# Attention steps of a fused two-layer kernel: exponentials ahead of three copies on ScalarE, the slab's lo part ahead of an output's lo part on VectorE

## What was changed

On ScalarE the exponentials of unit u-2 move from the end of the attention step to its beginning, ahead of the copies of the transposed queries and keys (`qkT`), of the transposed probabilities (`pT`) and of the output's hi part (`ahi`, L535). On VectorE the subtraction that makes the output's lo part (`alo`, L907) leaves the step and becomes `att_lo`; in layer 1, and for the first step of a slab in layer 2 except in slab `S2_OMLA`, it is called after `pre(s + 2)`, the lo part of a weight slab. For the second step of a slab it stays right behind the step, and in the three slabs where `pre` was already later (`late_cut`) the order is as before.

```diff
             def att(step):                                  # ScalarE
                 kind_base = 0 if step < 100 else 100
+                u = unit_of(step - LAG_E) if step - LAG_E >= kind_base else None
+                if u is not None:
+                    e.wait_ge(aM, u + 1)
...
+                        ins = e.activation(pr[:, u % 3, cols], sm[:, u % 2, cols], ACT.Exp,
...
+                    ins.then_inc(aE, 1)
                 u = unit_of(step)
...
-                u = unit_of(step - LAG_E) if step - LAG_E >= kind_base else None
...
             def att(step):                                  # VectorE
-                u, un, ul = (unit_of(step - lag) if step - lag >= kind_base else None
-                             for lag in (LAG_S, LAG_N, LAG_PV))
+                u, un = (unit_of(step - lag) if step - lag >= kind_base else None for lag in (LAG_S, LAG_N))
...
+            def att_lo(step):
+                kind_base = 0 if step < 100 else 100
+                ul = unit_of(step - LAG_PV) if step - LAG_PV >= kind_base else None
                 if ul is not None:
                     e.wait_ge(aH, ul + 1)
...
                     att(step)
                 if early_att(s):
                     pre(s + 2)
+                for step in steps_at(s):
+                    att_lo(step)
...
                 for step in steps[:1]:
                     att(step)
+                    if s == S2_OMLA:
+                        att_lo(step)
                 if early_att(s) and not late_cut(s) and s < S2_OUT - 1:
                     pre(s + 2)
+                for step in steps[:1] if s != S2_OMLA else []:
+                    att_lo(step)
                 for step in steps[1:]:
                     att(step)
+                    att_lo(step)
```

More of the change, by code:

```diff
@@ L510, in att @@
                 kind_base = 0 if step < 100 else 100
+                u = unit_of(step - LAG_E) if step - LAG_E >= kind_base else None
+                if u is not None:
+                    e.wait_ge(aM, u + 1)
+                    if u >= 3:
+                        e.wait_ge(aPT, u - 2)
+                    for h in range(HALVES):
+                        cols = slice(0, P) if h == 0 else slice(P, 3 * P)
+                        if u < 8:
+                            scale = cq[:, 0, h, u:u + 1]
+                        else:
+                            scale = (64 ** -0.5) if u < 16 else MLA_D ** -0.5
+                        ins = e.activation(pr[:, u % 3, cols], sm[:, u % 2, cols], ACT.Exp,
+                                           bias=nb[:, u % 3, h:h + 1], scale=scale,
+                                           accum_out=sums[:, u % 3, h:h + 1])
+                    if 8 <= u < 16:
+                        hd = swa_head(u)
+                        ins = e.activation(esink[:, u % 3, :], nb[:, u % 3, :], ACT.Exp,
+                                           bias=sinks[:, 0, hd:hd + 1])
+                    ins.then_inc(aE, 1)
                 u = unit_of(step)
```

## What the kernel has to compute

```
# layer 1: 8 heads of 128, causal (with 256 positions there is one own block)
q, k = rmsnorm(q, q_norm_g), rmsnorm(k, k_norm_g)
s = einsum('qd,kd->qk', q, k) * 128 ** -0.5;  s = where(causal, s, -1e30)
o = softmax(s) @ v
# layer 2: 8 sliding-window heads of 64 with a sink, then 8 latent heads of 96 (values of 64)
m = maximum(max(s), sink);  p = exp(s - m);  p = p / (sum(p) + exp(sink - m));  o = p @ v
o = softmax(where(causal, s * 96 ** -0.5, -inf)) @ v
# around them, in both layers
merged = sigmoid(g_a) * (o_a @ w_a) + sigmoid(g_b) * (o_b @ w_b);  x = x + merged @ w_out
```

## The kernel as it stood

| what | before |
|---|---|
| median of 3 runs | 831.24 us |
| the profiled execution's own time | 831.04 us |
| its span | 829.1 us |
| PE / DVE / ACT busy | 805.9 / 569.6 / 436.8 us |
| granted TensorE clock | 0.998 of full speed |
| PE idle, charged to `alo` L907 (the output's lo part) | 1.2 us in 2 waits, 0.7 the longest |
| layer 1: output product L1497 starts | 179.56, 187.39, 194.79, 201.52, 208.26 us |
| layer 1: `wlo` L843 starts between them | 184.52, 192.24, 199.34, 205.65 us |
| layer 1: gate product's evacuation L872 starts | 179.00, 186.73, 194.45 us, each with no idle time before it |
| layer 2: output product L1497 starts | 547.92, 553.01, 558.04, 562.99, 567.94, 572.89, 577.84, 582.35, 586.21, 590.05, 593.91, 597.44 us |

### One profiled run, no edit

How to read it: one execution, slowest core, us unless ns; L and a number is a source line. 1 busy time by engine, 2 the same in 40 slices (tenths; PEclk the granted TensorE clock), 3 DMA queues, 4 the chain that set the end, 5 groups by cost and what they waited for, 6 DMA issues and landing times.

```text
span 829.1 us, 14897 instructions
## 1 busy us (share of the span) xinstructions
PE 805.9 (97%) x5944; PEld 769.1 (93%) x5944; DVE 569.6 (69%) x729; ACT 436.8 (53%) x567; POOL 83.8 (10%) x94
## 2 busy tenths in 40 slices
PE   4999999999999999999999999999999999999996
PEld 4998888999999999999999899889999999999995
DVE  5895798666567777666777877777786655545553
ACT  5669855566344643434434667677545443344343
POOL 2030132000022000000000450500012000000000
PEclk9999999999999999999999999999999999999999
DMA  9998889667788888898887895564669898988941
GB/s 222 222 212 168 195 186 207 149 149 147 162 185 173 180 187 187 173 185 189 175 189 156 174 194 124 114 141 102 150 132 208 182 196 179 196 181 178 196 103 51
DMA packets 112781, 140.99 MB, mean 170 GB/s; under 512 B 5474, under 2 KB 95586, under 8 KB 112738
## 3 DMA queue, kind: packets, MB, share of 16 engines
q1 hardware_dynamic: 112594, 140.30, 79.8%
q10 hardware_dynamic: 144, 0.10, 0.0%
HBM read 139.33 MB, written 1.05 MB: 169 GB/s over the span
## 4 chain that ended last, share of the span: by engine, by line
PE 84%; DVE 8%; ACT 5%; issue 2%; DMA 1%; SPq 0%; DVEq 0%; ACTq 0%
PE ps L1362 26%; PE ps L1363 26%; PE ps L1364 26%; DVE wlo L843 3%; ACT whi L484 1%; PE ps L1497 1%; PE ps L1473 1%; PE ps L1460 1%; PE ps L1483 1%; DMA raw<-in_w_in 1%; ACT gate L604 1%; PE ps L1472 1%; DVE pr L992 1%; DVE ssqk L1003 1%; PE ps L1499 1%
## 5 line engine op out<-in xcount | busy, mean ns | idle before, releaser
L1362 PE MATMUL ps<-ahi,whi 128*128 128x256 f32 x1600 | 458.5, 287 | 13.0 <-DVE alo L858 11.4
L1363 PE MATMUL ps<-alo,whi 128*128 128x256 f32 x1600 | 454.5, 284 | 0.0
L1364 PE MATMUL ps<-ahi,wlo 128*128 128x256 f32 x1600 | 454.5, 284 | 0.0
L843 DVE TENSOR_TENSOR wlo<-raw,whi 128x2048 fp32r<-128x2048 f32 x131 | 302.7, 2312 | 183.2 <-ACT whi L484 183.1
L484 ACT ACTIVATE whi<-raw 128x2048 fp32r<-128x2048 f32 x131 | 250.3, 1912 | 210.5 <-PE ps L1364 190.7
L1362 PEld LDWEIGHTS ps<-ahi,whi 128*128 128x128 f32 x1600 | 308.6, 193 | 15.2 <-DVE wlo L919 11.4
L1363 PEld LDWEIGHTS ps<-alo,whi 128*128 128x128 f32 x1600 | 308.7, 193 | 0.5
L1364 PEld LDWEIGHTS ps<-ahi,wlo 128*128 128x128 f32 x1600 | 308.5, 193 | 0.0
L1362 PE MATMUL ps<-whi,ahi 128*128 128x512 f32 (+2 forms) x252 | 97.9, 388 | 0.0
L1363 PE MATMUL ps<-wlo,ahi 128*128 128x512 f32 (+2 forms) x252 | 97.1, 385 | 0.0
L1364 PE MATMUL ps<-whi,alo 128*128 128x512 f32 (+2 forms) x252 | 97.0, 385 | 0.0
(11 more groups left out here) (186 smaller groups left out, 608.0 us busy)
## 6 DMA issues: line engine op xcount, KB each, us to landing
raw<-in_w_in SPq DMA_DIRECT2D x80, 512.0 KB, 6.7
raw<-in_w_up SPq DMA_DIRECT2D x44, 512.0 KB, 6.5
raw<-in_w_gate SPq DMA_DIRECT2D x44, 512.0 KB, 6.6
raw<-in_w_down SPq DMA_DIRECT2D x44, 512.0 KB, 6.5
raw<-in_w_out SPq DMA_DIRECT2D x16, 512.0 KB, 6.0
raw<-in_w_proj_rnn SPq DMA_DIRECT2D x8, 512.0 KB, 6.3
raw<-in_w_proj_attn SPq DMA_DIRECT2D x8, 512.0 KB, 6.3
raw<-in_w_o_swa SPq DMA_DIRECT2D x4, 512.0 KB, 5.9
```

The source lines that it names most:

```text
L843: e.tensor_tensor(wlo[slot][:, :], raw[slot][:, :], whi[slot][:, :].bitcast(f32), ALU.subtract).then_inc(lo_ready, 1)
L1362: e.matmul(out, lhs[0], rhs[0], start=first, stop=False, skip_group_check=True)
L1363: e.matmul(out, lhs[0], rhs[1], start=False, stop=False, skip_group_check=True)
L1364: return e.matmul(out, lhs[1], rhs[0], start=False, stop=last, skip_group_check=True)
```

## Expected

TensorE was taken as the bound, busy 805.9 of 829.1 us. New waits of 7.4 us in layer 2 and 1.6 us in layer 1 summed to 9.0 us, giving 840.2 us, between 836.5 and 842.5.

## Timing with the edit

The edit cost 1.4% of the run time.

| what | before | after |
|---|---|---|
| median | 831.82 us over 4 runs (830.84 to 833.92) | 843.62 us over 4 runs (841.81 to 845.77) |
| ratio | | 1.0139, 95% interval 1.0112 to 1.0166 |
| profiled execution, its span | 831.04 us, 829.1 us | 843.75 us, 841.8 us |
| PE / DVE / ACT busy | 805.9 / 569.6 / 436.8 us | 809.3 / 570.0 / 436.9 us |
| granted TensorE clock of the span | 0.998 | 0.995 |

What follows compares the result with a forecast made beforehand.

Steps and rivals of the forecast that it cites:

- closed loop of gate, step, hi part and lo part: Layer 1, steps 7.8 us apart: 0.4 us more sits in this repeating chain and adds up over four slabs to 1.6 us.
- layer 2's sum: New TensorE waits at layer 2's output products, added slab by slab, less an old wait saved: 0.8+0.8+2.0+1.9+1.9-0.7+0.7 = 7.4 us.
- The two middle slabs: Layer 2, the slab whose next product was due at 567.94 and the next such slab: a new wait of 0.8 us each.
- the one ahead of them: Layer 2, the slab after the first one with two steps: a loss of about 0.7 us.
- the two of the output projection: Layer 2, fewer matmuls between steps: a wait of 2.0 us at the product of 593.91, about 1.9 in the slab ahead.
- first two-step slab: Layer 2, first slab with two steps: loses 1.9 us at 547.92 but saves the old 0.70 us wait behind it.

## Looking back

### Why the prediction was right and where it was wrong

**Main cause of the measured outcome.** Each matrix operand is split in two: ScalarE copies its hi part, and VectorE subtracts that to get its lo part. TensorE's next output product needs the one PSUM bank that the lo part of the last output gives back. With that lo part behind the lo part of a weight slab on VectorE, TensorE's waits for it went from 1.2 to 10.5 us. Putting it ahead again in layer 2 alone brought the kernel from 843.62 to 833.84 us; leaving VectorE's order wholly as before, with ScalarE's exponentials first, brought it to 831.89, against 832.46 for the kernel before in the same set of runs.

**What TensorE lacks.** The prediction said that TensorE is the bound, that the other two have slack, and that only the moment at which the bank comes free counts. Right: the busy times of all engines stayed within 4 us, and the span grew by 12.7.

**Why the new order could gain nothing.** The prediction said that ScalarE makes the slab's hi part after the output's hi part in any case, so VectorE waits for it with the output's input long there. Right in five of the six slabs of layer 2 that have two steps and output products: with the output's lo part first, VectorE still has 0.71 to 1.32 us of idle time before the slab's lo part. In the first of them it has none. The exchange put 0.43 us of work that frees TensorE behind a wait plus 2.29 us that frees nothing soon.

**Layer 1, forecast +1.6 us.** The prediction put 0.4 us more into a closed loop of gate, step, hi part and lo part, over four slabs. The sum is right, +1.68 by the starts of the output products, and the loop is there: read off the starts of the gate product's evacuation on VectorE it grew from 7.73 us a slab (179.00 to 186.73) to 8.07 (179.49 to 187.56), over the 7.83 us between TensorE's products before. That the sum came out so near is in part luck, as the four parts are not equal: the distances between products grew by 0.24, 0.66, 0.70 and 0.07 us, and 0.9 us of the 1.68 is charged as a wait for the lo part. The first two products below stand 8.06 us apart, VectorE's pace:

```profile
187.79 0.67 PE L1507 MATMUL ps<-pT,vv 128*128 128x256 f32 x2
195.85 0.67 PE L1507 MATMUL ps<-pT,vv 128*128 128x256 f32 x2 [0.44 <-DVE alo L910]
203.28 0.67 PE L1507 MATMUL ps<-pT,vv 128*128 128x256 f32 x2 [0.47 <-DVE alo L910]
```

**The earlier exponentials on ScalarE.** The prediction credited them with starting the slab's hi part 0.9 us earlier and otherwise said that they fill idle time. Right: with VectorE's new order but the exponentials last, the distance to the waiting product was 6.98 us, with both 6.10. With VectorE's order as before they are worth 0.1%, at the edge of the measurement.

**The step that failed: layer 2's sum, 7.4 us.** The prediction added up TensorE's new waits at the output product, slab by slab, to 7.4 us, and with 1.6 for layer 1 came to 840.2 us, at most 842.5; measured were 843.62. The waits were named rightly, and the sum for them was too small in two ways.

First, the size of each wait. The sum took the durations of the instructions or a little less and put nothing between them: 5.76 us from one product to the one that waits. Measured: 6.10, and another 0.08 before the product behind it. Each link of the chain took longer from start to start than its term: 0.41 us from the output's hi part to the slab's (0.36 in the sum), 1.94 from there to the slab's lo part (1.9), 2.33 to the output's lo part (2.25), and 0.57 from there to the product (0.4), the largest miss. That is 0.4 us a slab. The two middle slabs lost 1.23 us each and not 0.8, the one ahead of them 1.15 and not 0.7, the two of the output projection 2.3 and not 1.9 and 2.0. In the first two-step slab the sum of 1.2 was met, 1.21, by two misses that cancel: a loss of 2.01 us and not 1.9, and 0.80 saved behind it and not 0.7. Layer 2 without the clock makes +9.5 us.

Second, the clock. The sum had no term for it and gave no reason for leaving it out; before the change TensorE was granted 0.998 of full speed. Behind one of the new waits the clock fell to 0.50, which cost 1.5 us in the profiled execution. The two misses together carry the time out of the range: with the waits at their measured size and no fall, the sum would be 831.24 + 9.5 + 1.6 = 842.3 us. The times of the four runs go with their clocks:

| granted clock of the run | its time |
|---|---|
| 0.998 | 841.81 us |
| 0.995 | 843.49 us |
| 0.995 | 843.75 us |
| 0.993 | 845.77 us |

The run at 0.998 is inside the forecast range, 10.8 us above the profiled execution of before. Only the run of 843.75 us has a trace, so where the clock fell in the others is not known; the kernel before, too, ran at 0.993 to 0.999 and 830.82 to 836.06 us over 23 runs. The Trainium skill's page "TensorE: Matmul & The Clock Gate", section "A second HAM failure mode: psum-queue depth-cycling", describes a kernel whose TensorE idles briefly between groups of matmuls while PSUM banks are cycled, and whose clock then swings between its two levels. This trace agrees in part: full clock up to a wait of 2.08 us on a PSUM bank, then 0.50; but behind the five waits on the same bank ahead of that one, 0.98 to 2.09 us, the clock stayed full. In the stretch of layer 2's attention no fall stands in the traces of the kernel before, of the exponentials first with VectorE's order as before, or of the output's lo part first in all of layer 2, where no wait at the output product is over 0.7 us; each of the three traces with the long waits has one or two. That the waits bring the falls is borne out by these six traces and not proved: with two of the long waits taken away (839.90 us) the clock fell behind another, and which wait has a fall behind it is open.

The Trainium skill's page "Perfetto Trace Analysis", section "Optimization Strategy", says that one gap repeated on the engine that should be saturated can mean too few buffers in SBUF or PSUM. Here the gap of 0.98 us came back in three slabs in a row, at the single PSUM bank of the output product. No run tried a second bank for it, as the kernel uses all eight, so what that would give is not shown. The order alone was enough to close the gap.

### What to carry to other kernels

On an engine that works in program order, first make what frees a resource with a single buffer that the bound engine needs next, and the prefetch with a slab in hand after it. Before exchanging two instructions, look whose input comes first: if the one moved up waits for its input for longer than the one moved down takes (here 1.31 us against 0.43), it starts no earlier, and the exchange can only delay. To price a new wait on a chain across engines, take start-to-start times from engine to engine and not the durations laid end to end (0.4 us more on a chain of 5.8 here), and leave room in the range for the clock where TensorE would idle some 2 us at a time, as it did here.

### What was not expected of the hardware

In layer 2's attention the granted clock fell from 1.00 to 0.50 at waits of TensorE of only 1.86 to 2.78 us, between the last 0.2 us of the wait and some 1.5 us after its end (estimates from the granted clock of windows of 1 us), and stayed down for some 3 to 4 us; each fall cost 1.5 us (5.81 against 4.29 us, 6.52 against 5.03, 5.83 against 4.29, 5.10 against 3.60 between the same products). The length of the wait alone does not decide it: the longest one, 2.96 us with VectorE's new order and the exponentials last, had no fall behind it, and in the trace after the change the fall came behind the last of six waits, with two of the waits taken away behind the first.

Near the start, where the change does nothing, three of the six traces also show a fall, between 21 and 29 us. In these three TensorE waited twice within some 3 us, 0.55 to 1.05 us and then 1.00 or 1.01, and the clock fell in the second wait or just after it; in the three without a fall it waited once, 0.88 to 1.00 us. The first output product of layer 1 came at 173.08, 173.24 and 175.36 us in those with the fall and at 171.72, 171.87 and 172.01 in those without. So part of the spread between executions of one kernel can come from there.
